# Gates of an mLSTM mixer: bias added on ScalarE, values centred behind the stabiliser rows

### What does this kernel compute?

```python
qkv = jnp.concatenate([q, k, v], axis=-1)...            # (B, T, 3 * 1024)
gates = (qkv @ w_gates + b_gates).astype(jnp.float32)   # (B, T, 8)
ig, fg = gates[..., :H], gates[..., H:]                 # H = 4 heads
lf = jax.nn.log_sigmoid(fg)
h_m = mlstm_chunkwise(q, k * (Dh ** -0.5), v, ig, lf)
h_m = group_layer_norm(h_m.reshape(B, T, D_MLSTM), H, g_mh)
...
a = glu_a * jax.nn.sigmoid(glu_b)
a = causal_depthwise_conv(a, w_dw, b_dw)                # 31 taps
a = jax.nn.silu(group_layer_norm(a, N_CONV_GROUPS, g_cn, b_cn))
```

### What does the change do?

ScalarE's instruction stream gets the addition of the bias, behind the dummy Exp activation that loads its table. VectorE's addition goes, and its wait for the value transposes with it. VectorE's five stabiliser steps now stand ahead of the scaling of the value sums and the sixteen centring operations, which come directly ahead of the remaining taps of the last convolution pair.

```diff
@@ ScalarE @@
                 steps.did(act.activation(idle, zero, ACT.Exp))
                 steps.wait()
 
+                wait(act, place, gates_done, 1)
+                act.activation(gate_parts, PM[0][:], ACT.Identity, bias=bgate_all).then_inc(gates_biased.sem, 1)
                 wait(act, place, fg_done, 1)
                 steps.did(act.activation(gu, forget_gates, ACT.Abs))
@@ VectorE @@
-                long_conv(place, 6, 0, 12 if l == 0 else 22)
-
-                wait(dve, place, gates_done, 1)
-                wait(dve, place, vtr_done, 8)
-                dve.tensor_scalar(gate_parts, PM[0][:], bgate_all, None, ALU.add).then_inc(gates_biased.sem, 1)
+                begun = 12 if l == 0 else 22
+                long_conv(place, 6, 0, begun)
+
+                wait(dve, place, lsig_ready, 1)
+                steps.did(dve.scalar_tensor_tensor(glf, forget_gates, 0.0, gu, ALU.min, ALU.subtract))
+                steps.wait()
+
+                steps.did(dve.tensor_tensor_scan(gb, one_row, glf, 0.0, ALU.mult, ALU.add))
+                steps.wait()
+
+                wait(dve, place, ig_done, 1)
+                steps.did(dve.tensor_tensor(a_row, input_gates, gb, ALU.subtract))
+                steps.wait()
+                steps.did(dve.tensor_tensor_scan(max_row, a_row, a_row, 0.0, ALU.max, ALU.max))
+                steps.wait()
+                dve.tensor_tensor(m_row, gb, max_row, ALU.add).then_inc(mrow_ready.sem, 1)
+
                 wait(dve, place, vhalf_ready, 8)
                 for j in range(4, 8):
                     wait_taken(dve, place, O_VT + j)
...
                         dve.tensor_scalar(v, v, v_sums[:, at:at + 1], None, ALU.add).then_inc(vc_ready.sem, 1)
-                wait(dve, place, gates_biased, 1)
-                wait(dve, place, lsig_ready, 1)
-                steps.did(dve.scalar_tensor_tensor(glf, forget_gates, 0.0, gu, ALU.min, ALU.subtract))
-                steps.wait()
...
-                dve.tensor_tensor(m_row, gb, max_row, ALU.add).then_inc(mrow_ready.sem, 1)
-                long_conv(place, 6, 12 if l == 0 else 22)
+                long_conv(place, 6, begun)
```

More of the change, by code:

```diff
@@ L1842, in _ @@
                 dve.tensor_tensor(m_row, gb, max_row, ALU.add).then_inc(mrow_ready.sem, 1)
-                long_conv(place, 6, 12 if l == 0 else 22)
+                wait(dve, place, vhalf_ready, 8)
+                for j in range(4, 8):
+                    wait_taken(dve, place, O_VT + j)
+                steps.did(dve.tensor_scalar(v_sums, v_sums, -1.0 / (2 * P), None, ALU.mult))
+                steps.wait()
+                for s in range(BLK):
+                    for hd in range(HEADS):
+                        at = s * HEADS + hd
+                        v = vtok[:, s, hd * 2 * P:(hd + 1) * 2 * P]
+                        dve.tensor_scalar(v, v, v_sums[:, at:at + 1], None, ALU.add).then_inc(vc_ready.sem, 1)
+                long_conv(place, 6, begun)
                 for t in range(NT):
```

### What does the profiler show before the change?

How to read it: one execution, slowest core, us unless ns; L and a number is a source line. 1 busy time by engine, 2 the same in 40 slices (tenths; PEclk the granted TensorE clock), 3 DMA queues, 4 the chain that set the end, 5 groups by cost and what they waited for, 6 DMA issues and landing times.

```text
span 2530.4 us, 29267 instructions
## 1 busy us (share of the span) xinstructions
PE 2410.5 (95%) x10750; PEld 1908.9 (75%) x10750; DVE 1356.2 (54%) x2070; ACT 963.0 (38%) x1526; POOL 1116.7 (44%) x554
## 2 busy tenths in 40 slices
PE   4989799999999999889999999998999999999998
PEld 4866577878888878666777888876775668788887
DVE  6889845873533799974566112265566433412222
ACT  3347443331332335754233223335533432422332
POOL 2578512534434639761263444462431014444443
PEclk7999899989999999999999999999997999999999
DMA  6522102525545423220122323322330003233232
GB/s 236 192 83 69 58 26 82 188 92 183 166 153 171 152 73 101 63 73 26 42 83 80 95 91 100 99 76 72 91 84 26 1 26 100 80 95 99 92 99 75
DMA packets 215222, 239.88 MB, mean 95 GB/s; under 512 B 9738, under 2 KB 188746, under 8 KB 215114
## 3 DMA queue, kind: packets, MB, share of 16 engines
q1 hardware_dynamic: 215114, 238.45, 29.9%
HBM read 236.32 MB, written 2.10 MB: 94 GB/s over the span
## 4 chain that ended last, share of the span: by engine, by line
PE 80%; DVE 10%; issue 2%; ACT 1%; POOL 1%; DMA 0%; DVEq 0%; SPq 0%; ACTq 0%; POOLq 0%
PE product L2245 22%; PE product L2246 21%; PE product L2247 21%; DVE side L1668 5%; PE side L2750 2%; PE product L2321 2%; PE side L2548 1%; PE product L2572 1%; PE product L2772 1%; PE side L2760 1%; PE side L2307 1%; PE side L2314 1%; PE side L2341 1%; PE side L2566 1%; PE product L2341 1%
## 5 line engine op out<-in xcount | busy, mean ns | idle before, releaser
L869 POOL TENSOR_TENSOR ring_low<-ring_f,ring_high 128x1024 fp32r<-128x1024 f32 (+1 forms) x350 | 847.3, 2426 | 1260.0 <-ACT ring_high L978 1259.8
L2245 PE MATMUL product<-slot_r,ring_high 128*128 128x512 f32 x2792 | 1107.5, 397 | 43.5 <-ACT slot_f L1162 9.8
L2246 PE MATMUL product<-slot_r,ring_low 128*128 128x512 f32 x2792 | 1094.2, 392 | 0.0
L2247 PE MATMUL product<-slot_r,ring_high 128*128 128x512 f32 x2792 | 1093.9, 392 | 0.0
L2245 PEld LDWEIGHTS product<-slot_r,ring_high 128*128 128x128 f32 x2792 | 529.0, 189 | 173.5 <-issue 32.7
L978 ACT ACTIVATE ring_high<-ring_f 128x1024 fp32r<-128x1024 f32 (+1 forms) x350 | 367.7, 1054 | 704.2 <-DMA ring_f<-in_w_ff 340.9
L2247 PEld LDWEIGHTS product<-slot_r,ring_high 128*128 128x128 f32 x2792 | 528.5, 189 | 112.6
L2246 PEld LDWEIGHTS product<-slot_r,ring_low 128*128 128x128 f32 x2792 | 529.3, 190 | 110.5 <-issue 1.7
L1634 DVE SCALAR_TENSOR_TENSOR va<-product,sqt 128x512 f32<-128x512 f32 x96 | 66.2, 691 | 354.7 <-ACT sqt L1057 353.1
L1668 DVE SCALAR_TENSOR_TENSOR side<-slot_f,cols,side 128x512 f32<-128x512 f32 x332 | 220.6, 744 | 0.0
L1647 DVE TENSOR_TENSOR slot_f<-product,slot_f 128x512 f32<-128x512 f32 x64 | 44.1, 690 | 184.2 <-PE product L2247 184.2
(11 more groups left out here) (282 smaller groups left out, 2201.4 us busy)
## 6 DMA issues: line engine op xcount, KB each, us to landing
ring_f<-in_w_ff SPq DMA_DIRECT2D x128, 512.0 KB, 3.6
slot_f<-in_w_ada SPq DMA_DIRECT2D x48, 1024.0 KB, 6.1
ring_f<-in_w_in SPq DMA_DIRECT2D x96, 512.0 KB, 3.7
ring_f<-in_w_out SPq DMA_DIRECT2D x40, 512.0 KB, 3.5
ring_f<-in_w_up SPq DMA_DIRECT2D x32, 512.0 KB, 3.7
ring_f<-in_w_down SPq DMA_DIRECT2D x32, 512.0 KB, 3.4
slot_f<-in_x SPq DMA_DIRECT2D x4, 512.0 KB, 9.1
ring_f<-in_w_v SPq DMA_DIRECT2D x4, 512.0 KB, 3.8
```

The lines of the kernel that those rows point to most:

```text
L869: pool.tensor_tensor(ring_low[:, s, :, 0:n], ring_f[:, s, :, 0:n], ring_high[:, s, :, 0:n].bitcast(F32), ALU.subtract).then_inc(low_ready. ...
L2245: pe.matmul(out_ap, high, rhs_high, start=start, stop=False)
L2246: pe.matmul(out_ap, low, rhs_high, start=False, stop=False)
L2247: return pe.matmul(out_ap, high, rhs_low, start=False, stop=stop)
```

### How fast was the old version?

| what | value |
|---|---|
| runs | 2528.18, 2543.45, 2544.61 us (median 2543.45) |
| profiled execution | 2532.14 us, span 2530.4 us |
| busy: PE, PEld, DVE, ACT, POOL | 95%, 75%, 54%, 38%, 44% of the span |
| chain that ended last | PE 80%, DVE 10% of the span |
| ACT eviction of 128x512 from PSUM (L1057) | 594 ns, mean of 96 |
| granted TensorE clock, mean | 0.96 |

### Faster or slower?

The edit cost 1.2% of the run time.

| | before | after |
|---|---|---|
| median | 2544.03 us (2528.18 to 2544.99, 4 runs) | 2571.11 us (2568.5 to 2576.26, 4 runs) |
| profiled execution, its span | 2532.14, 2530.4 us | 2576.26, 2574.4 us |
| granted clock, mean | 0.96 | 0.946 |

The ratio is 1.0124, with a 95% interval of 1.0085 to 1.0162: the kernel became slower, by 27 us between the medians.

A forecast was written before the change was run, and what follows sets the result against it. TensorE was taken to set the end over most of the span, standing still for VectorE around the gates. Layer 0's +3.7 us and layer 1's -3.7 us sum to about nothing: 2541 us, within 2527 to 2550.

The forecast's parts named there:

- The bias on ScalarE is short and lets TensorE start 4.1 us sooner in layer 1.: Layer 1 gates: bias takes about 0.6 us on ScalarE; first row-picking matmul starts at 1093.0 instead of 1097.1 us.
- The 0.3 us forecast for layer 0: Layer 0 gates: first row-picking matmul starts at about 262.1 instead of 262.4 us, a gain lost in the channel-means wait.
- The centring comes behind the rows and delays the rest of the convolution by 3.3 to 4.2 us in layer 0 and 0.4 us in layer 1.: VectorE at the gates: 4.3 us centring plus 0.2 us scaling move behind stabiliser rows, which start 1.2 us sooner in layer 0.
- The price of 0.2 us for the scaling of the sums: VectorE behind the stabiliser rows: scaling the value sums was priced at 0.2 us, beside 4.3 us for centring.
- In layer 0 the delay goes straight into TensorE's wait at the channel means.: Layer 0 channel means: TensorE already waits 9.5 us for the convolution, so the 3.3 to 4.2 us add to that wait.
- In layer 1 no wait stands, and 3.7 us are won.: Layer 1: TensorE keeps its 4.1 us until the third mean, gives back about 0.4 us, and gains 3.7 us.
- The loss of layer 0 and the gain of layer 1 cancel.: Both layers summed: +3.7 us in layer 0 and -3.7 us in layer 1, about nothing.
- The strongest way to a slower kernel: TensorE's clock stays low longer behind layer 0's wait and layer 1 loses most of its gain: some 8 us, 2551 us; slower by over 1%: 0.03.

### Why was the prediction wrong?

The main cause of the measured slowdown (2571.11 against 2544.03 us, ratio 1.0124) is that the sixteen centring operations, moved behind the stabiliser rows, met a stretch in which GpSimd is busy, and were held by its instructions: 14.82 and 14.85 us in the two layers, where the same operations took 5.25 and 4.29 us before. With GpSimd made to wait until they were done, and nothing else different, they took 4.29 us and the kernel 2529.04 us; with the same operations in a form that runs beside GpSimd they took 6.36 us and the kernel 2542.64 us. A mixer here is the stretch from a layer's gate sums to its last product with the values. The two mixers together took 29.3 us more than before in the changed kernel, 1.3 us more with GpSimd waiting and 11.8 us more with the other form; most of what is left between the three profiled executions is the attention of the second block, whose code was the same and which took 156.5, 138.0 and 140.0 us in them.

- *The bias on ScalarE is short and lets TensorE start 4.1 us sooner in layer 1.* Right: it took 0.69 us and the wait fell from 7.31 to 3.21 us. With the bias alone moved, layer 1's mixer became 6.0 us shorter, though the time of the kernel moved only to 2536.98 us, ratio 0.9984, within its uncertainty. The 0.3 us forecast for layer 0 came too (a wait of 3.21 us, not 3.55) and, as forecast, was lost behind it.
- *The centring comes behind the rows and delays the rest of the convolution by 3.3 to 4.2 us in layer 0 and 0.4 us in layer 1.* This is the step that failed: its price for sixteen operations, 4.3 us, was read from layer 1, where GpSimd stood still from 1095.5 to 1103.37 us, and was carried to a place where GpSimd runs two kinds of instructions without a gap. The term measured 14.8 us in each layer. The price of 0.2 us for the scaling of the sums was too low as well, by 1.1 us: it took 1.25 us in the new place. The 0.2 us stood in none of the rows that the forecast named; the trace of the kernel before has 0.16 us in layer 1 and 1.16 us in layer 0. The forecast even had a hint in hand, that centring took longer in layer 0 than in layer 1, and didn't ask what ran beside it: GpSimd was in an addition there until 264.63 us, and one centring operation took 1.30 us and ended 0.15 us behind it.
- *In layer 0 the delay goes straight into TensorE's wait at the channel means.* Right in kind: the wait grew from 9.49 to 24.46 us. *In layer 1 no wait stands, and 3.7 us are won.* The same failed price made a wait of 12.23 us there, and the matmuls behind it cost 7 us more, at a granted clock of 0.90 instead of 0.98.
- *The loss of layer 0 and the gain of layer 1 cancel.* Without the hold-up they do: with GpSimd quiet during the centring layer 0's mixer took 4.4 us more than before and layer 1's 3.1 us less, where +3.7 and -3.7 had been forecast. One execution shows this, and mixers that should be equal differed by up to 4.7 us, so how close it came is in part luck.
- *The strongest way to a slower kernel* was named as the clock behind the longer wait of layer 0, with 8 us. In layer 0 TensorE's busy time rose by only 0.8 us; the clock did cost, but in layer 1, behind a wait that the forecast hadn't.

The Trainium skill bears on the step that failed. "SBUF — State Buffer", section "Who interferes with whom", says that VectorE in a two-port mode, which tensor_scalar can enter when its operands allow it, shares a pair of ports with GpSimd, that the pair is locked for a whole instruction, and that whichever comes second is blocked. The trace agrees on the exclusion and on its grain: one centring operation lasted 2.47 us against 0.35 beside a GpSimd instruction of 2.44 us, and in the kernel in which VectorE wasn't held that GpSimd instruction lasted 6.16 us. The same section says that a VectorE operation with one SBUF input outside those modes doesn't contend; the trace agrees, 6.36 us for sixteen beside a busy GpSimd. By its rule that the first to issue goes ahead, one expects GpSimd, which came 1.73 us into the row, to wait for at most the operation under way. In the changed kernel it did just that, and GpSimd's instructions then held the following ones; with the same order and the bias left on VectorE it was held for the whole rest of the row. Both were measured at the same distance, so a row of short operations has no fixed outcome here.

### What carries over to other kernels?

A duration belongs to the place where it was read: before moving VectorE operations of the fast SBUF-to-SBUF form, look at what GpSimd does in the new place, and take the price from a stretch with the same neighbour. Such a row of operations beside a busy GpSimd came out at 4.3 us in some kernels here and at 14.8 us in others, without a difference in the program that explains it; either keep the two apart with a wait, which here took 28.0 us off the two mixers, or take a form that is slower alone and steady beside GpSimd, which took off 17.5 us. Two executions of two kernels are compared stage by stage: a stage that neither touches, here the attention, can differ by 18 us. A change that trades one wait for another should be costed in the stage that will wait, here the channel means.

### What did the hardware show that had not been expected?

- The loser of the exclusion isn't fixed by the order of instructions in the program. GpSimd's instruction came 1.73 us behind the first of sixteen operations in two kernels, and was let in at once in one (2.44 us) and held in the other (6.16 us), each time in both layers alike. With the bias alone moved it came 2.4 to 2.6 us behind and was held too (3.97 and 4.14 us).
- The exclusion isn't the centring's alone. The first two convolution taps behind it read two tiles of SBUF each, and here too either side could lose: a GpSimd instruction came 0.2 us behind the start of the first tap in two kernels; with the other form the two taps took 3.58 us instead of 1.4, and with GpSimd made to wait its instruction took 3.52 us instead of 2.4.
- Once GpSimd was in, VectorE got one operation of 0.26 us through for each GpSimd instruction of 1.3 to 2.4 us, each ending 0.15 us behind it. GpSimd lost almost nothing by it (2.44 against 2.40 us).
- The attention of the second block took 138.0 to 156.5 us in the eight profiled executions, at granted clocks of 0.91 to 0.78, in no order with what was done to the gates: 138.0 us stands beside a loss of 1.3 us in the mixers and beside the largest, 33.7 us. What sets it stays open, and with one profile of each kernel it isn't shown whether a change at the gates can tilt it. Two single profiles compared as a whole would have put 12.8 us of it down to the change.
